# Decay exponents of a Mamba-2 scan: row bias as matmuls of three bf16 parts, one mask matmul and one exponential per four heads

## The edit

The bias of a row, ln dt - acum, is no longer the bias operand of ScalarE's exponential. VectorE splits it into three bf16 parts (`nac16`), and TensorE adds each part to four heads at once, with an identity matrix as weights and the part broadcast along 128 columns. The mask is likewise added by one matmul of 512 columns for four heads in place of four of 128. ScalarE then takes one exponential of 128x512 in place of four of 128x128. The tables `lndt`, `nacum` and `w2` have one buffer in place of two.

```diff
@@ decay_mm
             if k == 0:
-                wait(e, dt_dve, t, "lo")
+                wait(e, dt_dve, t, "nacum")
                 wait(e, res_dve, c - 2, 1)
...
+            A4 = ps[:, 2 + k % 2, :].rearrange("p (h l) -> p h l", h=4)
+            e.matmul(A4, identb[:], bc(negtri[:].unsqueeze(1), [128, 4, 128]), start=True, stop=False, skip_group_check=True)
+            for part in range(3):
+                row = nac16[t % 2][:, part, j * H + 4 * k:j * H + 4 * k + 4]
+                e.matmul(A4, identb[:], bc(row.unsqueeze(2), [128, 4, 128]), start=False, stop=False, skip_group_check=True)
             for h in range(4 * k, 4 * k + 4):
-                A = ps[:, 2 + k % 2, (h % 4) * 128:(h % 4 + 1) * 128]
                 hj = j * H + h
-                e.matmul(A, bc(dtA16[t % 2][:, 0, hj:hj + 1], [128, 128]), tri16[:], start=True, stop=False)
-                e.matmul(A, bc(dtA16[t % 2][:, 1, hj:hj + 1], [128, 128]), tri16[:], start=False, stop=False)
-                m = e.matmul(A, identb[:], negtri[:], start=False, stop=True)
+                for part in range(2):
+                    m = e.matmul(A4[:, h % 4, :], bc(dtA16[t % 2][:, part, hj:hj + 1], [128, 128]), tri16[:], start=False,
+                                 stop=h % 4 == 3 and part == 1, skip_group_check=True)
             m.then_inc(*ssd_mm.did(c, "decay", k))
@@ decay_exp
-            for h in range(4 * k, 4 * k + 4):
-                hj = j * H + h
-                m = e.activation(EM[(6 * c + k) % 4][:, h % 4, :], ps[:, 2 + k % 2, (h % 4) * 128:(h % 4 + 1) * 128],
-                                 AF.Exp, bias=nacum[t % 2][:, hj:hj + 1], scale=1.0)
+            m = e.activation(EM[(6 * c + k) % 4][:], ps[:, 2 + k % 2, :].rearrange("p (h l) -> p h l", h=4), AF.Exp)
@@ softplus
-            e.activation(lndt[t % 2][:], d, AF.Ln).then_inc(*dt_act.did(t, "ln"))
+            wait(e, dt_dve, t - 1, "rest", 0)
+            e.activation(lndt[:], d, AF.Ln).then_inc(*dt_act.did(t, "ln"))
@@ chunk_scales
-            wait(e, ssd_pool, c - 3, "xw")
-            e.tensor_tensor(w2[t % 2][:], sm[t % 2][:, 1, :], dt_tok[t % 2][:], ALU.mult).then_inc(*ssd_dve.did(t, "w2"))
+            wait(e, ssd_pool, c - 1, "xw")
+            e.tensor_tensor(w2[:], sm[t % 2][:, 1, :], dt_tok[t % 2][:], ALU.mult).then_inc(*ssd_dve.did(t, "w2"))
@@ dt_sums
-            e.tensor_tensor(nacum[t % 2][:], lndt[t % 2][:], s[:, 0, :], ALU.subtract).then_inc(*dt_dve.did(t, "nacum"))
+            r, n16 = nacum, nac16[t % 2]
+            wait(e, ssd_mm, 2 * t - 3, "decay", 5)
+            e.tensor_tensor(r[:], lndt[:], s[:, 0, :], ALU.subtract).then_inc(*dt_dve.did(t, "rest", 0))
+            for part in range(3):
+                e.wait_ge(*dt_dve.after(t, "rest", part))
+                e.tensor_copy(n16[:, part, :], r[:]).then_inc(*dt_dve.did(*((t, "part", part) if part < 2 else (t, "nacum"))))
+                if part < 2:
+                    e.wait_ge(*dt_dve.after(t, "part", part))
+                    e.tensor_tensor(r[:], r[:], n16[:, part, :], ALU.subtract).then_inc(*dt_dve.did(t, "rest", part + 1))
```

More of the change, by code:

```diff
@@ L657, in build_pass @@
     dt_tok = [sb(pst, f"dt_tok{i}", [128, 2 * H]) for i in range(2)]
-    lndt = [sb(pst, f"lndt{i}", [128, 2 * H]) for i in range(2)]
+    lndt = sb(pst, "lndt", [128, 2 * H])
     sm = [sb(pst, f"sm{i}", [128, 3, 2 * H]) for i in range(2)]
-    nacum = [sb(pst, f"nacum{i}", [128, 2 * H]) for i in range(2)]
+    nacum = sb(pst, "nacum", [128, 2 * H])
+    nac16 = [sb(pst, f"nac16{i}", [128, 3, 2 * H], BF16) for i in range(2)]
     dtA = sb(pst, "dtA", [128, 2 * H])
     dtA16 = [sb(pst, f"dtA16{i}", [128, 2, 2 * H], BF16) for i in range(2)]
-    w2 = [sb(pst, f"w2{i}", [128, 2 * H]) for i in range(2)]
+    w2 = sb(pst, "w2", [128, 2 * H])
     cdecH = [sb(pst, f"cdecH{i}", [128, 2, 12]) for i in range(2)]
@@ L1514, in weigh_x @@
             e.tensor_tensor(xw[:].rearrange("p (h d) -> p h d", h=H), x_tok[t % 2][:, j, :].rearrange("p (h d) -> p h d", h=H),
-                            heads(w2[t % 2][:, j * H:(j + 1) * H], H), ALU.mult).then_inc(*ssd_pool.did(c, "xw"))
+                            heads(w2[:, j * H:(j + 1) * H], H), ALU.mult).then_inc(*ssd_pool.did(c, "xw"))
         def decay_state(e, c):
```

## The computation

```python
    acum = jnp.cumsum(dtc * a.reshape(G, R), axis=2)
    diff = acum[:, :, :, None] - acum[:, :, None]
    causal = jnp.tril(jnp.ones((Q, Q), dtype=bool))[:, :, None, None]
    decay = jnp.exp(jnp.where(causal, diff, -jnp.inf))
    cb = jnp.einsum('bclgn,bcsgn->bclsg', cc, bc)
    mix = cb[..., None] * decay * dtc[:, :, None]
    y_diag = jnp.einsum('bclsgr,bcsgrp->bclgrp', mix, xc)
    decay_to_end = jnp.exp(acum[:, :, -1:] - acum)
    chunk_states = jnp.einsum('bclgn,bclgr,bclgrp->bcgrpn', bc, decay_to_end * dtc, xc)
    chunk_decay = jnp.exp(acum[:, :, -1])
...
    x = x + jnp.concatenate([y_ssd, y_pool], axis=-1) @ w_out
```

## The kernel as it stood

| | before |
|---|---|
| time, median of 3 | 1587.85 us |
| time of the profiled execution | 1587.34 us |
| its span, slowest core | 1585.8 us |
| TensorE busy | 1119.8 us (71%) |
| VectorE busy | 922.8 us (58%) |
| ScalarE busy | 845.8 us (53%) |
| GpSimd busy | 427.3 us (27%) |

### One profiled run, no edit

One profiled execution on the slowest core, in us unless ns is written; L12 is line 12 of the kernel. 1 busy time (PEld: TensorE's weight loads), 2 busy tenths in 40 slices (PEclk: granted clock), 3 DMA queues, 4 the chain that ended last, 5 costly groups with the idle time before them and its releaser, 6 DMA issues. The chain is left out here.

```text
span 1585.8 us, 29569 instructions; the slowest of 8 cores (1573.7 to 1585.8 us)
## 1 busy us (share of the span) xinstructions
PE 1119.8 (71%) x8103; PEld 664.1 (42%) x8103; DVE 922.8 (58%) x1670; ACT 845.8 (53%) x1850; POOL 427.3 (27%) x842
## 2 busy tenths in 40 slices
PE   0140036777787777878777787289499999997997
PEld 0030014555554555545455554144244444443543
DVE  0026735666567675656767664069339839935872
ACT  0120026675565667556565743278438838844751
POOL 5006511222212132221313230545106405401310
PEclk9965558999999999999999999589799999998999
DMA  9944400001110111111010001599631022022002
GB/s 132 159 88 164 165 28 28 14 29 41 41 42 1 41 41 42 41 41 42 2 41 28 28 28 54 118 201 156 108 107 54 2 97 64 1 82 72 1 9 95
DMA packets 45157, 100.21 MB, mean 63 GB/s; under 512 B 7041, under 2 KB 22073, under 8 KB 44884
## 3 DMA queue, kind: packets, MB, share of 16 engines
q0 software_dynamic: 20832, 30.07, 13.1%
q1 hardware_dynamic: 22340, 60.89, 12.3%
q10 hardware_dynamic: 1824, 7.37, 1.2%
HBM read 103.90 MB, written 25.56 MB: 82 GB/s over the span
## 5 line engine op out<-in xcount | busy, mean ns | idle before, releaser
L1985 PE MATMUL ps<-hn2T,w_up_sb 128*128 128x512 bf16 x1408 | 310.6, 381 | 5.1 <-DVE hn2T L1745 5.1
L1738 DVE SCALAR_TENSOR_TENSOR A<-R,vecB,A 128x512 f32<-128x512 f32 x352 | 243.4, 748 | 35.5 <-ACT A L1880 29.1
L1306 DVE SCALAR_TENSOR_TENSOR Acc<-Rst,vecA,Acc 128x256 f32<-128x256 f32 x384 | 192.9, 504 | 82.6 <-POOL halo L1505 52.8
L1985 PEld LDWEIGHTS ps<-hn2T,w_up_sb 128*128 128x128 bf16 x1408 | 136.6, 98 | 168.4 <-issue 9.5
L742 PE MATMUL ps<-hnT,WA 128*128 128x256 bf16 x1280 | 177.3, 286 | 9.4 <-ACT Acc L1063 8.3
L1861 POOL COPY halo<-R 128x2 f32<-128x2 f32 x176 | 86.5, 491 | 344.7 <-ACT R L1879 341.8
L1793 PE MATMUL ps<-w_dn_sb,actT 128*128 128x512 bf16 x704 | 157.3, 383 | 21.0 <-DMA w_dn_sb<-w_down 20.0
L1879 ACT ACTIVATE R<-ps 128x512 f32<-128x512 f32 x176 | 105.0, 597 | 71.9 <-PE ps L1985 59.9
L742 PEld LDWEIGHTS ps<-hnT,WA 128*128 128x128 bf16 x1280 | 125.7, 103 | 32.8 <-issue 11.5
L1880 ACT ACTIVATE A<-ps,vecB 128x512 f32<-128x512 f32 x176 | 136.1, 773 | 0.0
L1041 ACT ACTIVATE EM<-ps,nacum 128x128 bf16<-128x128 f32 x384 | 110.6, 394 | 4.5 <-PE ps L774 4.1
(11 more groups left out here) (253 smaller groups left out, 2063.3 us busy)
## 6 DMA issues: line engine op xcount, KB each, us to landing
w_up_sb<-w_up POOLq DMA_DIRECT2D x10, 1024.0 KB, 51.8
xin<-x_p SPq DMA_DIRECT2D x16, 512.0 KB, 4.5
xres<-x_p SPq DMA_DIRECT2D x16, 512.0 KB, 4.1
x2s<-xres SPq DMA_DIRECT2D x16, 512.0 KB, 2.9
xb<-x2s SPq DMA_DIRECT2D x16, 512.0 KB, 6.3
xr<-x2s SPq DMA_DIRECT2D x16, 512.0 KB, 4.7
y_p<-xr SPq DMA_DIRECT2D x16, 512.0 KB, 2.7
Hb<-st_ssm SPq DMA_DIRECT2D x12, 512.0 KB, 3.8
```

The source lines that it names most:

```text
L1306: e.scalar_tensor_tensor(Acc[n % 6][:], Rst[n % 4][:, k:k + T1], cw(k, gi), Acc[n % 6][:], ALU.mult, ALU.add).then_inc(*conv_dve.did(n, k))
L1738: e.scalar_tensor_tensor(At(half, fc), Rt(half, fc)[:, k:k + T2], fw(k, cc), At(half, fc), ALU.mult, ALU.add).then_inc(*up_dve.did(t, fc, ...
L1985: m = e.matmul(ps[:, 2 * half + fc % 2, :], w_up_sb[:, kc, cc * 128:(cc + 1) * 128], hn2T[:, kc, :], start=kc == 0, stop=kc == 7)
```

## Expected

VectorE was taken to set the pace in each chunk's first half, TensorE in the second. Odd chunks' 10 to 20 us plus 5 to 10 us for the rest made about +20 us: 1607 us, range 1588 to 1628.

## Measured

The edit cost 1.3% of the run time.

The kernel after takes 1608.68 us (median), the kernel before, run beside it, 1586.82 us. The ratio is 1.0132 with a 95% interval of 1.0109 to 1.0155, so the change costs about 21 us.

A forecast was written before the change was run, and what follows sets the result against it.

The forecast's parts named there:

- ScalarE's relief: One 512-column exponential for four narrow ones: 0.5 us saved per block, about 50 us over 96 blocks, counted as nothing.
- A wide matmul: On TensorE, four wide matmuls come and four narrow go: +0.64 us per block, 62 us over 96.
- The added columns of blocks 2 to 5: In each chunk, +2.6 us on TensorE, mostly filling waits for VectorE; 0.3 us a chunk left unhidden.
- Odd chunks: Blocks 0 and 1, ahead of the first yoff, cost +2.6 us at the lower clock, +1.3 at full: 10 to 20 us.
- Even chunks: Later start and longer bias split hide behind four cdecH copies, 3.10 us; 0 to 1 us allowed there.
- The way to 1575 us: Earlier PSUM release; first-half TensorE waits absorb all added columns, full clock kept: about 1575 us; chance of faster 0.19.

## Afterwards

### Why the prediction was right

The forecast was 1607 us, slower; measured were 1608.68 us. The main cause is what the change puts ahead of the first `yoff_mm` (yoff for short) of each chunk, at a place where VectorE has nothing else to do. Two things stand there: TensorE's wide matmuls for blocks 0 and 1, and in even chunks the serial splitting of the bias that TensorE must wait for. With blocks 0 and 1 put back, and TensorE waiting for the split only at block 2, but with blocks 2 to 5 still changed, the kernel took 1591.85 us beside 1589.1 us for the kernel before, a ratio of 1.0014 (0.9998 to 1.0029) in place of 1.0132.

Below, the start of a chunk is the time from its C B^T matmul to VectorE's first operation on yoff, the mix is VectorE's product of the decays with C B^T, and xw is GpSimd's product of x and its weights. An even chunk is the first of the two that share the small tables. Figures by chunk are from the traces of all 8 cores.

Point by point:

- **ScalarE's relief was given no worth.** Right. The exponentials fall from 384 of 394 ns to 96 of 601 ns. With only this done, and the row bias left out, the kernel took 1592.14 us beside 1589.1 us, a ratio of 1.0020 (0.9995 to 1.0045), though ScalarE was busy 49.5 us less.
- **A wide matmul was priced at 0.215 us, a narrow one at 0.054 us, so +0.64 us per block of four heads.** Right. TensorE's start of an even chunk grew by two blocks: from block 0's first matmul to the first yoff it takes 3.49 us where it took 2.21 us, +1.28 us.
- **The added columns of blocks 2 to 5 were to fill waits for VectorE, all but 0.3 us a chunk.** Right: TensorE's wait for the mixed decays fell from 42.8 to 9.3 us in 540 us, and with only these blocks changed, the splitting included, the scan took 657.4 us, against 657.1 before. They cost nothing that can be measured.
- **Odd chunks were to lose 10 to 20 us, as the start runs at the lower clock.** The size was right, the reason for its upper half was not. They lost 8 times 1.49 = 12 us, 1.32 us of each 1.49 in the start. The sum had allowed up to 2.6 us a chunk by doubling every added column. The windows of one odd start show why that is too much (us, busy times of PE, PEld, DVE, ACT and POOL with counts, granted clock, DMA share, GB/s), on core 3 before:

```profile
607.00:608.00 1.00, 0.89 (x9) 0.92 (x10) 0.00 (x0) 0.74 (x3) 1.00 (x1) 0.50 0.84 328
610.00:611.00 1.00, 1.00 (x11) 0.85 (x9) 0.00 (x0) 0.99 (x4) 0.00 (x0) 0.80 0.00 0
611.00:612.00 1.00, 1.00 (x12) 0.86 (x10) 0.27 (x1) 1.00 (x5) 0.00 (x0) 1.00 0.00 0
```

and after:

```profile
622.00:623.00 1.00, 1.00 (x6) 0.41 (x4) 0.00 (x0) 0.85 (x2) 1.00 (x1) 0.51 0.08 33
624.00:625.00 1.00, 1.00 (x9) 0.72 (x8) 0.00 (x0) 0.14 (x1) 0.00 (x0) 0.50 0.00 0
625.00:626.00 1.00, 1.00 (x7) 0.49 (x6) 0.00 (x0) 1.00 (x1) 0.00 (x0) 0.78 0.00 0
626.00:627.00 1.00, 1.00 (x16) 0.93 (x13) 0.00 (x0) 0.74 (x2) 0.00 (x0) 1.00 0.00 0
```

  Both starts follow a pause of TensorE of 3.6 us, and in both block 0 begins at half clock (1.2 GHz). Before, the clock is back at full (2.4 GHz) within the window that begins at 610.00 us, when blocks 0 and 1 have just been written; after, within the one that begins at 625.00 us, when part of block 1 is still to come. The extra work has not made the slow stretch longer to match: over the 48 odd starts of chunks 3 to 13 on 8 cores, half clock covers 3.31 us of a start before and 3.34 us after, on average. It has pushed other work past its end, where a column costs half, so the two blocks cost 1.3 us here as they do at full clock.
- **Even chunks were to hide the later start behind four small copies of VectorE, 3.10 us.** This step was wrong in its reason, and that its amount came out is luck. It allowed 0 to 1 us for each of the 8 even chunks and 0.3 us for each of the 16 chunks for blocks 2 to 5, which it added up to 5 to 10 us, though it makes 4.8 to 12.8; even chunks lost 8 times 0.95 = 7.6 us. The 3.10 us came from the one even chunk of six in which the copies ran into GpSimd's product xw. In most even chunks they take 0.51 us, and by the median the start grew by 2.43 us, from 3.82 to 6.25. What gave most of it back was another operation that the prediction didn't look at. Before, VectorE's first mix of an even chunk ran into xw and took up to 2.27 us; after, it comes when xw is over and takes 0.42 to 0.44 us, so the stretch behind the start is 1.83 us shorter (24.46 to 22.63, medians). 2.43-1.83 = 0.6 us is what remains before the second half.
- **The way to 1575 us: TensorE's waits take in all added columns, ScalarE's relief shows, and the busier TensorE keeps its full clock.** It did not come: the waits took in the columns of blocks 2 to 5 only, the relief showed no gain, and the granted clock in the scan was 0.955 before and 0.957 after (means of the 8 cores).

The two parts of the main cause were also taken singly. With the splitting alone, and TensorE waiting for its end, the kernel lost 5.4 us (ratio 1.0034, 1.0021 to 1.0047). With the columns and the wide exponential but no splitting it lost 10.8 us (1.0068, 1.0044 to 1.0093). Together that is 16.2 us, against 21 us for the whole change, and the intervals allow the sums to agree. The traces put it otherwise. There the scan is 1.4 us longer with the splitting alone and 11.3 us with the columns alone, together 12.7 us, against 18.4 us for the whole change. So the splitting by itself costs hardly anything in the scan: an even chunk takes 51.54 us with it and 51.62 us without. What else that kernel lost lies outside the scan, and no run tells why. The loss of odd chunks is that of the columns, 1.28 of 1.49 us; even chunks lose 0.95 us only with both parts, and 0.16 us with the columns alone.

In even chunks the start grows by 0.66 us with the splitting, 0.79 us with the columns and 2.20 us with both, and the stretch behind it gives back 0.3, 0.7 and 1.5 us (means). What is left over stands in the second half of the chunk: from the last eviction of the output transposes to the next C B^T it took 22.6 us with the splitting alone, 23.2 with the columns alone, 23.1 before and 23.4 after. The clock was at its lower level for 2.4, 3.2, 3.3 and 3.9 us of it. In chunks 2 to 10 single such stretches last 22.5 to 25 us for the same work. In the kernel after on core 3, one of 25 us and one of 22.7 us:

```profile
596.80:621.80 25.00, 17.03 (x101) 9.29 (x102) 10.40 (x22) 8.99 (x22) 4.37 (x13) 0.86 0.18 61
692.00:714.70 22.70, 14.24 (x101) 8.21 (x102) 10.67 (x22) 9.23 (x22) 4.81 (x13) 0.99 0.18 58
```

The count of matmuls is the same, 101, and the mean granted clock is 0.86 in one and 0.99 in the other. That the change shifts where the slow stretches fall, and that this is the rest of its price, fits these figures but was not tried by itself.

### What to carry to other kernels

Before work is moved from one engine to another, ask at each of its places which engine is waited for there. The same 0.64 us per block were free in blocks 2 to 5, where TensorE waited for VectorE, and cost in full in blocks 0 and 1 of the odd chunks, where VectorE waited for TensorE. A late conversion into several parts is a serial chain of small operations, about 0.3 us each, and belongs where nobody waits for its end. Two delays of one start should be summed together and not singly: here each was mostly made good in the even chunks, and both together were not. And a delay may come back if it moves an operation out of another engine's way, so a slow instance of a group (here 3.10 us beside 0.51 us) should be compared with the others of the group before a sum rests on it.

### What the runs showed of the hardware

- VectorE's multiplication of two SBUF tensors took 0.42 us alone and 2.27 us when GpSimd's product of SBUF tensors had begun before it; it ended 0.28 us after GpSimd's. VectorE's product with one input in PSUM took 0.69 us in both cases. The Trainium skill, on the page "SBUF — State Buffer" in the section "Who interferes with whom", says that a VectorE instruction with two SBUF inputs contends with a GpSimd instruction that reads SBUF, that the order of issue decides which of the two is held up, and that a VectorE instruction with at most one SBUF input doesn't contend outside the modes that use both of VectorE's ports. This case's trace agrees, by the numbers just given.
- Four copies of 64x12 elements took 0.51 us when GpSimd's product began with the last of them, and 3.10 us when it began between the first and the second: the second copy then took 2.73 us and ended 0.02 us after the product.
- Work added at the lower granted clock did not cost its price at that clock: two blocks that would take 2.6 us more at 1.2 GHz throughout made the start of an odd chunk 1.32 us longer, since the clock rose to 2.4 GHz while they still ran (half clock for 3.34 us of a start, 3.31 us before).
- With the wide exponential alone all eight cores had a mean granted clock of 0.893 to 0.897, where the kernel before had 0.901 to 0.907. The fall is in the scan, 0.955 to 0.940. No run tells why; it leaves room for a small gain of ScalarE's relief that the lower clock has taken away, at most 0.015 times 657 = 10 us by an estimate from these figures.
